# Half of K made inside attention, denominators inverted over 8 partitions, V tiles and the first u columns earlier

## What was changed

K tiles are numbered by head pair first (hp = u // 4) instead of by tokens first. The first eight (heads 0 to 3) are made in the bridge; the other eight inside iterations 1 to 5 of attention, in the two spare accumulator banks that also make later queries, and VectorE copies both of their halves. The V tiles use other banks, start when the last scan is done, and scores 0 to 2 stand between V tiles in TensorE's order. The four Q blocks of the bridge get banks and buffers of their own. The sum and the output of group 3 of the recurrent part move into iteration 0 of attention. Denominators: one row of 512 is spread by DMA to 8 partitions x 64, inverted there, stored to DRAM and broadcast by DMA to 64 partitions; the scaling is done one iteration later. The x tiles for the output projection are requested inside attention (two after iteration 26, two after the spread of iteration 31), and the last iteration's inversion and scaling stand between blocks of the output projection. For the second sequence, the first 128 u columns of w_in are loaded into a buffer of their own two blocks earlier, the u matmuls and the first gates move ahead, and the exponentials of group 0 come before the last square of y; gelu comes ahead of the square roots. The loads of w_uq move.

```diff
     K_BANK = (1, 3, 5, 1, 3, 2, 5, 4)
+    K_SLOT = {1: {1: 8, 2: 9}, 2: {2: 10}, 3: {1: 11, 2: 12}, 4: {2: 13}, 5: {1: 14, 2: 15}}
...
 # SyncE
+            def spread_den(s, it):
+                b = it % 2
+                e.wait_ge(*CPY.at(s, it))
+                e.dma_start(out=dsp[b][0:8, :], in_=yo_a[b][64:65, :].rearrange("p (a b) -> p a b", a=8)).then_inc(*DSP[b].tick(s, it))
+            def store_den(s, it):
+                b = it % 2
+                e.wait_ge(*RDN.at(s, it))
+                e.dma_start(out=den_d[b:b + 1, :].rearrange("p (a b) -> (p a) b", a=8), in_=drc[b][0:8, :]).then_inc(*DRO[b].tick(s, it))
+            def broadcast_den(s, it):
+                b = it % 2
+                e.wait_ge(*DRO[b].at(s, it))
+                if it >= 2:
+                    e.wait_ge(*YM.at(s, it - 2))
+                e.dma_start(out=rden[b][0:64, :], in_=den_d[b:b + 1, :].to_broadcast([64, 512])).then_inc(*DBC[b].tick(s, it))
...
-                e.wait_ge(*SMM.at(s, NU - 1))
-                for blk in range(4):
-                    e.dma_start(out=xr[blk][:, :], in_=x[s, tk(blk), :]).then_inc(*XRD[blk].tick(s, blk))
+                for it in range(31):
+                    spread_den(s, it)
+                    store_den(s, it)
+                    broadcast_den(s, it)
+                    if it == 26:
+                        load_xr(s, 0)
+                        load_xr(s, 1)
+                spread_den(s, 31)
+                load_xr(s, 2)
+                load_xr(s, 3)
...
 # TensorE, bridge
-                q_head(s, 0)
...
-                for u in range(NB):
-                    v_mm(s, u)
-                    if u < 2:
-                        q_tail(s, 2 + u)
-                    k_mm(s, u)
...
-                score(s, 0)
-                score(s, 1)
+                k_mm(s, 0)
+                q_transpose(s, 0)
+                k_mm(s, 1)
+                q_transpose(s, 1)
+                k_mm(s, 2)
+                k_mm(s, 3)
+                q_transpose(s, 2)
+                k_mm(s, 4)
+                v_mm(s, 0)
+                v_mm(s, 1)
+                k_mm(s, 5)
+                v_mm(s, 2)
+                k_mm(s, 6)
+                v_mm(s, 3)
+                q_transpose(s, 3)
+                v_mm(s, 4)
+                k_mm(s, 7)
+                for v in range(5, NB):
+                    v_mm(s, v)
+                    if v == 7:
+                        e.wait_ge(*KPED.at(s, 7))
+                        e.wait_ge(*QTE.at(s, 3))
+                        e.wait_ge(*KEA.at(s, 5))
+                        score(s, 0)
+                    if v == 9:
+                        e.wait_ge(*KEA.at(s, 7))
+                        e.wait_ge(*KEV.at(s, 7))
+                        score(s, 1)
+                    if v == 12:
+                        score(s, 2)
...
 # TensorE, attention(s, u)
-                if u == first or u == first + 2:
-                    later_q_mm(s, it, (u - first) // 2)
+                if u == first:
+                    later_q_mm(s, it, 0)
+                if u == first + 2 - it % 2:
+                    if k_slot(it, 1) is not None:
+                        later_k_mm(s, it, 1)
+                    else:
+                        later_q_mm(s, it, 1)
+                if u == first + 3 and k_slot(it, 2) is not None:
+                    later_k_mm(s, it, 2)
...
 # VectorE
-            def den_recip(s, it, half):
-                cols = slice(half * 256, (half + 1) * 256)
-                e.reciprocal(out=rden[0:64, cols], in_=yo_a[64:128, cols]).then_inc(*RDN.tick(s, it, half))
+            def den_recip(s, it):
+                e.wait_ge(*DSP[it % 2].at(s, it))
+                if it >= 2:
+                    e.wait_ge(*DRO[it % 2].at(s, it - 2))
+                e.reciprocal(out=drc[it % 2][0:8, :], in_=dsp[it % 2][0:8, :]).then_inc(*RDN.tick(s, it))
...
-                for it in range(33):
+                for it in range(32):
                     if it > 0:
                         pv_copy(s, it - 1)
-                        if it == 32:
-                            group_ms(s, 0)
-                        den_recip(s, it - 1, 0)
                     later_q_half(s, it, 0)
+                    if it == 0:
+                        lru_sum(s, 3)
+                    later_k_evacuate(s, it, 1)
                     if it > 0:
-                        den_recip(s, it - 1, 1)
+                        den_recip(s, it - 1)
                     later_q_half(s, it, 1)
-                    if it > 0:
-                        pv_scale(s, it - 1)
+                    if it == 0:
+                        lru_out(s, 3)
+                    later_k_evacuate(s, it, 2)
+                    if it > 1:
+                        pv_scale(s, it - 2)
+                pv_copy(s, 31)
+                group_ms(s, 0)
...
 # ScalarE, second sequence: group 0 ahead of the last y_square
                     lru_tanh(s, 0, 0, 1)
+                    lru_exp(s, 0, 0, 0)
+                    lru_exp(s, 0, 0, 1)
...
 # GpSimd, token slot 12 of the second sequence
                         e.wait_ge(*DNM.at(s - 1, 10, 1))
-                        load_w_uq(s)
+                        e.dma_start(out=w_u0e[:, :, :], in_=w_in_v[:, :, 0:128]).then_inc(*WU0.tick(s))
```

More of the change, by code:

```diff
@@ L144, in emit_program @@
     hd = [sb(f"hd{i}", R + (145408, 173056)[i], F32, [T]) for i in range(2)]
+    hl = [sb(f"hl{i}", R + 40960 + 8192 * i, F32, [T]) for i in range(2)]
     QT = [sb(f"QT{i}", R + 57344 + 8192 * i, BF16, [8, 512]) for i in range(2)]
@@ L149, in emit_program @@
     yTm = sb("yTm", R + 73728, BF16, [4, T])
-    qst = [sb(f"qst{i}", R + (36352, 191488, 184320)[i], BF16, [8, 96]) for i in range(3)]
-    qt1 = [sb(f"qt1{i}", R + (37888, 193024, 185856)[i], F32, [8, 32]) for i in range(3)]
-    qt2 = [sb(f"qt2{i}", R + (38912, 194048, 186880)[i], F32, [8, 32]) for i in range(3)]
+    QST_AT = (36352, 65536, 69120, 72704)
+    qst = [sb(f"qst{i}", R + QST_AT[i], BF16, [8, 96]) for i in range(4)]
+    qt1 = [sb(f"qt1{i}", R + QST_AT[i] + 1536, F32, [8, 32]) for i in range(4)]
+    qt2 = [sb(f"qt2{i}", R + QST_AT[i] + 2560, F32, [8, 32]) for i in range(4)]
     PT = [sb(f"PT{i}", R + 173056 + 3072 * i, BF16, [3, 512]) for i in range(3)]
-    rden = sb("rden", R + 182272, F32, [512])
-    yo_a = sb("yo_a", R + 184320, F32, [512])
+    rden = [sb(f"rden{i}", R + (182272, 191488)[i], F32, [512]) for i in range(2)]
+    yo_a = [sb(f"yo_a{i}", R + (184320, 194560)[i], F32, [512]) for i in range(2)]
+    dsp = [sb(f"dsp{i}", R + 193536 + 256 * i, F32, [64]) for i in range(2)]
+    drc = [sb(f"drc{i}", R + 194048 + 256 * i, F32, [64]) for i in range(2)]
     NHALF = 8 * 4 * NB
@@ L289, in emit_program @@
     RDN = sig("den_recip")
+    DSP = [sig(f"den_spread{i}", 16) for i in range(2)]
+    DRO = [sig(f"den_row_out{i}", 16) for i in range(2)]
+    DBC = [sig(f"den_broadcast{i}", 16) for i in range(2)]
     YM = sig("ym_done")
@@ L513, in u_mm @@
                 for k in range(8):
-                    i = e.matmul(bank(t), w_in_f[:, k, c * 128:(c + 1) * 128], xnT[:, NTILE - 1 - t, k, :], start=k == 0, stop=k == 7)
+                    w = w_u0e[:, k, :] if s > 0 and c == 0 else w_in_f[:, k, c * 128:(c + 1) * 128]
+                    i = e.matmul(bank(t), w, xnT[:, NTILE - 1 - t, k, :], start=k == 0, stop=k == 7)
                 i.then_inc(*FU.tick(s, c, t))
@@ L551, in lru_gates, with q_mm @@
                     i.then_inc(*GTM.tick(s, c, p, it, gi))
[L553 to L556, removed]
+            def q_mm(s, blk):
+                if blk == 0:
+                    e.wait_ge(*GG.at(s, 3, 3))
+                    e.wait_ge(*WUQ.at(s))
                 for n in range(2):
+                    if blk >= 2 and n == 0:
+                        e.wait_ge(*TAN.at(s, 3, 1, 1, blk - 2))
                     for k in range(2):
-                        i = e.matmul(bank(2 * (blk % 2) + n)[:, 0:384], cqT[:, k, tk(blk)], w_uq_b[:, k, n * 384:(n + 1) * 384], start=k == 0, stop=k == 1)
+                        i = e.matmul(bank(2 * blk + n)[:, 0:384], cqT[:, k, tk(blk)], w_uq_b[:, k, n * 384:(n + 1) * 384], start=k == 0, stop=k == 1)
                     i.then_inc(*QMM.tick(s, blk, n))
             def v_mm(s, v):
+                if v == 0:
+                    e.wait_ge(*SCN.at(s, 3, 1, 1))
                 if v >= 2:
@@ L565, in v_mm, with q_transpose @@
                 else:
-                    e.wait_ge(*TAN.at(s, 3, 1, 1, 0))
-                i = e.matmul(bank(4 + v % 2), ckvT[:, tk(v)], w_ukv_b[:, 512:1024], start=True, stop=True)
+                    e.wait_ge(*QNP.at(s, 3, v))
+                i = e.matmul(bank(6 + v % 2), ckvT[:, tk(v)], w_ukv_b[:, 512:1024], start=True, stop=True)
                 i.then_inc(*VMM.tick(s, v))
-            def q_tail(s, blk):
-                e.wait_ge(*QPE.at(s, blk, 1))
[L572 to L576, removed]
+            def q_transpose(s, blk):
+                if blk < 3:
```

(102 more changed lines are left out.)

173 lines of the change are left out of this document (95 added, 78 removed).

## The computation

```python
proj = rms_norm(x) @ w_in            # lru_x 512, lru_g 512, q_lat 256, kv_lat 128, k_rope 32
# recurrent part, 512 wide
xc = depthwise_conv(lru_x, 4 taps)
r, i = sigmoid(gates(xc))            # block-diagonal 64x64, two directions
a = exp(-8 * r * softplus(-lam)); u = sqrt(1 - a*a) * (i * xc)
y_lru = gelu(lru_g) * (scan_forward(a, u) + scan_backward(a, u))
# attention, 8 heads: q and k are 64 + 32 (rope) wide, v is 64 wide
q = rms_norm(q_lat) @ w_uq; k_nope, v = rms_norm(kv_lat) @ w_ukv
y_mla = softmax(q @ k.T / sqrt(96)) @ v
h = x + concat(rms_norm(y_lru), rms_norm(y_mla)) @ w_o
u = depthwise_conv(rms_norm(h) @ w_up, 3 taps); g, val = split(u)   # 2 x 2816
out = rms_norm(h + (silu(g) * val) @ w_down)
```

## Where the time went without the edit

| | before |
|---|---|
| time, median of 3 runs | 2039.9 us (2037.4 to 2042.83) |
| profiled execution, its time | 2050.12 us |
| its span on the slowest core (core 3) | 2048.8 us |
| PE busy, share of the span | 1847.7 us, 90% |
| DVE (VectorE) busy | 1502.0 us, 73% |
| ACT (ScalarE) busy | 1258.1 us, 61% |
| mean granted clock of core 3 | 0.946 |

### One profiled run, no edit

How to read it: one execution, slowest core, us unless ns; L and a number is a source line. 1 busy time by engine, 2 the same in 40 slices (tenths; PEclk the granted TensorE clock), 3 DMA queues, 4 the chain that set the end, 5 groups by cost and what they waited for, 6 DMA issues and landing times.

```text
span 2048.8 us, 27142 instructions; the slowest of 8 cores (2026.6 to 2048.8 us)
## 1 busy us (share of the span) xinstructions
PE 1847.7 (90%) x9024; PEld 830.0 (41%) x9024; DVE 1502.0 (73%) x1505; ACT 1258.1 (61%) x1299; POOL 391.4 (19%) x584
## 2 busy tenths in 40 slices
PE   5676499999999999999996758999989999999998
PEld 2322244443444444444542223444344444444443
DVE  3789868776978898844546996788687988986322
ACT  4699799997444444413438988999935444443110
POOL 4400301232211111102330012023231111110100
PEclk9887799999999999999998878999999999999987
DMA  9200100021945565547560001000274554452332
GB/s 238 36 1 0 31 1 1 1 42 47 272 72 53 58 62 56 53 98 207 155 111 26 0 1 32 1 1 1 42 216 145 62 62 52 57 62 47 123 103 82
DMA packets 134967, 138.85 MB, mean 68 GB/s; under 512 B 97840, under 2 KB 104752, under 8 KB 134832
## 3 DMA queue, kind: packets, MB, share of 16 engines
q0 software_dynamic: 109728, 47.07, 20.5%
q1 hardware_dynamic: 25104, 90.05, 13.7%
HBM read 148.50 MB, written 33.55 MB: 89 GB/s over the span
## 4 chain that ended last, share of the span: by engine, by line
PE 75%; issue 6%; ACT 6%; DVE 6%; DMA 3%; POOL 2%; DVEq 0%; SPq 0%; ACTq 0%; POOLq 0%
PE ps L692 30%; PE ps L708 13%; PE ps L623 11%; PE ps L640 11%; PE ps L526 3%; PE ps L514 2%; DVE h1t L1294 2%; DMA w_in_f<-w_in 1%; PE ps L549 1%; DMA xt<-x 1%; PE ps L484 1%; ACT ra L923 1%; ACT a L945 1%; DMA hr<-out 1%; PE ps L606 1%
## 5 line engine op out<-in xcount | busy, mean ns | idle before, releaser
L692 PE MATMUL ps<-hnT,wupb 128*128 128x512 bf16 x2816 | 608.8, 379 | 2.7 <-ACT hnT L985 2.7
L975 ACT ACTIVATE PT<-ps 128x1536 bf16<-128x1536 f32 x342 | 467.4, 1475 | 15.5 <-PE ps L623 11.2
L692 PEld LDWEIGHTS ps<-hnT,wupb 128*128 128x128 bf16 x2816 | 275.2, 98 | 333.9 <-issue 3.0
L994 ACT ACTIVATE acc<-ps,CST 128x1024 f32<-128x1024 f32 x176 | 211.3, 1200 | 265.7 <-PE ps L692 265.7
L623 PE MATMUL ps<-QT,KT 96*128 96x512 bf16 x1024 | 279.5, 381 | 6.2 <-DVE KT L1240 4.5
L640 PE MATMUL ps<-PT,VA 128*128 128x512 bf16 x1024 | 279.2, 381 | 0.0
L1316 DVE SCALAR_TENSOR_TENSOR acc<-ps,CST,acc 128x1023 f32<-128x1023 f32 (+1 forms) x176 | 225.3, 1280 | 51.8 <-ACT acc L994 47.2
L1320 DVE SCALAR_TENSOR_TENSOR acc<-ps,CST,acc 128x1023 f32<-128x1023 f32 (+1 forms) x176 | 225.9, 1283 | 19.1 <-DVE acc L1316 0.9
L1251 DVE RECIPROCAL rden<-yo_a 64x256 f32<-64x256 f32 x128 | 220.9, 1737 | 7.1
L1039 ACT ACTIVATE ysq<-yo 128x1024 bf16<-128x1024 f32 x32 | 33.8, 1056 | 217.7 <-DVE yo L1340 217.7
L1619 POOL DMA_DIRECT2D wupb<-w_up x88 | 78.0, 894 | 467.0 <-PE ps L692 418.7
(11 more groups left out here) (165 smaller groups left out, 2311.8 us busy)
## 6 DMA issues: line engine op xcount, KB each, us to landing
wupb<-w_up POOLq DMA_DIRECT2D x88, 256.0 KB, 6.1
xt<-x SPq DMA_DIRECT2D x32, 512.0 KB, 8.4
xr<-x SPq DMA_DIRECT2D x32, 512.0 KB, 7.0
out<-h1t SPq DMA_DIRECT2D x32, 512.0 KB, 4.3
hr<-out SPq DMA_DIRECT2D x32, 512.0 KB, 5.5
out<-yo SPq DMA_DIRECT2D x32, 512.0 KB, 3.3
wdbA<-w_down POOLq DMA_DIRECT2D x22, 256.0 KB, 7.6
wdbB<-w_down POOLq DMA_DIRECT2D x18, 256.0 KB, 7.6
```

What stands on the lines that cost most here:

```text
L692: i = e.matmul(bank(part * 4 + t), wupb[j % 2][:, k, part * 128:(part + 1) * 128], hnT[:, k, t * 512:(t + 1) * 512], start=k == 0, stop=k ...
L975: e.activation(out=PT[u % 3][:, 0:n, :], in_=PS[:, 3 * (u % 2):3 * (u % 2) + n, :], func=AF.Exp).then_inc(*EXPD.tick(s, u))
L994: i = e.activation(out=acc[part][:, hf * HT:(hf + 1) * HT].rearrange("p (a b) -> p a b", a=2), in_=PS[:, part * 4 + hf * 2:part * 4 + hf * ...
```

## Measured

Faster: a run takes 0.72% less time than it did.

The changed kernel takes 2025.04 us (median of 5 runs, 2022.41 to 2028.4) against 2038.9 us before on the same chip: a ratio of 0.9928, 95% interval 0.9906 to 0.9949, 13.9 us less. The profiled execution took 2025.04 us, its slowest core (core 5) 2023.2 us. That of before took 2050.12 us: its slowest core spent 166.00 us in the last 704 matmuls of the down projection, at a mean granted clock of 0.90 from 1880 us on, where most other cores spent 151.96 (core 5 at 0.99). Ratios leave out executions in which one die ran at a visibly lower granted clock, such as one of 2283.01 us at 0.82 to 0.83.

What follows compares the result with a forecast made beforehand. The prediction took attention as bound by TensorE, the output projection by VectorE, and no engine as full in the bridge. Its terms were 2039.9 - 22 + 6 - 7 - 2 = 2015 us, range 2000 to 2032.

Steps and rivals of the forecast that it cites:

- The bridge: Between recurrent part and attention: eight K tiles ahead instead of 16, first PV near 249, 10 to 12 us per sequence, 22 in all.
- first exp near 242 us: In the bridge: ScalarE's q rescaling, table, q copies and K copies added up, first exp near 242 instead of 256.9.
- K inside attention: In attention: eight added K matmuls and their waits on VectorE cost about 3 us per sequence, minus 6.
- The denominators' DMAs fit into an iteration: In attention: the denominators' three DMAs should fit in an iteration of 7.5 us.
- the reciprocals were off the path: In attention: 107 us of VectorE reciprocals come off a path that is not the limit, freeing time for K copies.
- The way to slower: In attention: VectorE waits for denominators' DMAs, TensorE for its copies, 1 us in each of 64 iterations, 2065 us; slower 0.08.
- The output projection: After attention: bound by VectorE, gains about 1 us in each sequence.
- Between the sequences: TensorE's 4.15 us wait for the first w_in columns goes, reordered exponentials give about 3 more: plus 7.

## Review

### Why the prediction was right in direction and too large in size

The forecast was 2015 us, 25 us of gain; the time was 2025.04, 14 us of gain. The main cause of the gain is the order of the work, in the bridge between the recurrent part and attention (18 us in two sequences) and between the sequences (8 to 10 us). Most of what took it back is the half of K made inside attention (10 us in two sequences) and the inversion of the last denominators by DMA (2.8 us on the mean of the cores, 7.6 on the slowest).

**The bridge: 22 us forecast, 18 found, for another reason than was given.** The first matmul of scores by V (the first PV) moved from 34.2 to 25.1 us after ScalarE's first rescaling of q, 9.1 us in a sequence. The forecast gave the credit to eight K tiles instead of 16. That step failed: with all 16 K tiles made in the bridge and the rest of the change kept, the first PV came 25.1 to 26.3 us after the rescaling, and iteration 0 of attention ended no later on the whole (33.8 and 34.7 us after the rescaling in the two sequences, against 34.6 and 34.3 with eight, means of the cores). The cause shown for most of it is that VectorE makes the rope products of all four Q blocks ahead of the last two scans: with those of blocks 2 and 3 alone put back between and behind these scans, the first PV came at 31.45 us on seven of eight cores, 6.3 us later, and the kernel lost about 10 us. The forecast added up ScalarE's operations without waits and came to a first exp near 242 us; it came at 242.81. But before the change ScalarE had waited 3.16 and 4.57 us in this stretch for transposed q, and the forecast gave no reason why these waits should go. The ropes gave it, so that its end came out within about 2 us is partly luck. The remaining 2.8 us up to 34.2 were not isolated; Q banks and buffers of their own and V tiles in an order of their own are what is left. Moving the recurrent output into attention was not it: with that put back, the first PV came at 24.6 us.

**K inside attention: 3 us per sequence forecast, 5.0 measured.** Iterations 1 to 5 went from 37.37 to 42.37 us. With these K tiles left out they took 37.14 us, with all K in the bridge 37.33, and that kernel took 2017.92 us, 7 us less than the change. The forecast took eight matmuls and short waits; the trace shows 3.1 us more work and 2.0 us of idle time on a TensorE that had had almost none.

**The denominators' DMAs fit into an iteration, and the reciprocals were off the path: right for 26 iterations of 32.** Iterations 6 to 31 took 193.47 us before and 192.74 after, although VectorE was rid of 90 us of reciprocals in a sequence. With all denominators inverted directly on VectorE again these iterations took the same time, but iterations 1 to 5, in which VectorE also copies K, took 44.18 us instead of 42.4: there the new route saves 1.8 us. The way to slower that was feared, 1 us per iteration by VectorE's waits for the round trips, did not occur: VectorE waited 35.2 us for the denominators' DMAs in one sequence's attention, time that it had to spare.

**The output projection: 1 us of gain in each sequence forecast, 2.1 and 0.7 us of loss measured (means of the eight cores; 4.8 and 2.8 on the slowest).** This is the step with the wrong sign. The forecast priced the move by VectorE's work and gave no price to the transfers of the last iteration, which have no iteration behind them to hide in. There they meet x tiles and outputs of 512 KB and columns of w_up: the 2 KB store took 9.2 us to land, the broadcast 7.5 us, and on the slowest core VectorE waited 1.5 us for the broadcast and 4.3 us for projections that had come late, where before it waited 1.1 us for projections alone. With the last iteration's inversion put back on VectorE, in the 3.4 us in which it otherwise waits for the group scales, the stretch from the first group sums to the long run of up tiles was 84.7 us on all cores whose rows show it, against 85.3 to 89.9 with the DMAs, and the kernel took 2020.88 us. The Trainium skill, DMA: Bandwidth & Descriptors, section "Issuing engines are not separate DMA queues", says that all transfers of a core run on the same 16 DMA engines and interleave, whichever engine issued them. The rows agree, with 2.8 us for the median broadcast inside attention and 7.5 us for the one beside these loads and stores.

**Between the sequences: 7 us forecast, 8 to 10 measured.** With that part put back the kernel took 2035.03 us, 10 us more than the change (8.6 by the ratios), and the stretch from the last up tile of the first sequence to the first q rescaling of the second took 7.9 us more on the mean of the cores. TensorE's wait of 4.15 us for the u columns is gone as forecast; the rest, put at 3 us for the exponentials ahead of the last square, came to 4 to 6 us, and which of the reordered gates, exponentials and gelu gave it was not isolated.

The terms add up, roughly. On the mean of the eight cores of the two profiled executions the bridge gave 19.2 us, the stretch between the sequences 8.2 and iterations 6 to 31 0.8; K took 10.1, the output projection 2.8 and iteration 0 0.3. That leaves 15.0 us, against 13.9 by the run times. From the slowest core before to the slowest after it is 11.7, leaving out the last down projection, where the former ran at a lower clock.

Two numbers of the forecast do not follow from its own rows. It had VectorE copying V and K until 254.2 us, but the last V copies ended at 254.8 and the last K copy at 255.5. And 1 us in each of 64 iterations on top of 2015 is 2079, not the 2065 that it gave for the way to slower.

### What to carry to other kernels

Work that moves from a bridge into a stage where one engine is full is paid there in full, with its waits; it earns only if the bridge then really ends earlier, so look first for what the bridge's last event waits for. Put small operations that other engines wait for ahead of long ones in an engine's program order: here two Q blocks' rope products cost the first PV 6.3 us when they stood between and behind two scans. A small transfer on the chain is priced at the traffic of the place where it ends up, and the last pass of a pipelined chain, which has nothing to hide behind, deserves its own route.

### What the runs showed of the hardware

GpSimd's rope additions of 128x128 took 0.46 us each when all eight ran ahead of VectorE's scans, and 2.31 and 2.57 us beside a sum and the output product before the change; in the run with two blocks' ropes put back, one took 2.50 us beside a scan, and those after the last scan 0.46. The scans kept their 2.35 us. The Trainium skill, SBUF — State Buffer, section "SBUF: two separate sides", says that VectorE and GpSimd share a port pair as an exclusive lock, which a VectorE operation with two operands in SBUF also takes against a GpSimd operation that reads SBUF. The scans, the sum and the product read at least two operands from SBUF and the additions read theirs there, and the rows agree with it.

TensorE's granted clock was low at the start of attention. Windows of 240 to 258 us after the change, first core 5, then core 6 (us, busy us of PE, PEld, DVE, ACT and POOL, the granted clock, the DMA share, GB/s):

```profile
240.00:258.00 18.00, 14.64 (x36) 4.85 (x37) 9.32 (x14) 8.15 (x8) 0.00 (x0) 0.53 0.00 0
```

```profile
240.00:258.00 18.00, 15.46 (x75) 6.81 (x76) 13.54 (x20) 13.95 (x11) 2.84 (x2) 1.00 0.01 1
```

On core 5 the clock was 0.53, nearly all of that stretch at the level of 1.2 GHz, and groups of three score matmuls took 1.44 to 1.49 us; from 258 to 270 us it was 1.00, the level of 2.4 GHz, and they took 0.81. In the 24 us ahead, TensorE had been busy for 14.4. On core 6 the clock was 1.00 in the same 18 us, and its first PV came 22.2 us after the first rescaling instead of 25.1; in the 24 us that end as long after its first rescaling TensorE had been busy for 14.1. Before the change (core 3) the clock was 0.53 from 260 to 264 us, right behind the first PV, and 1.00 from 264 to 270.

The low level is paid in iteration 0 too: from the first PV to the copy of its result it took 9.0 to 10.7 us on the seven cores whose first PV came at 25.1, 7.6 on core 6, and 9.1 to 10.0 before the change. Whether a first PV that comes earlier meets the low level for longer no run isolated. It can also last beyond iteration 0: with the last inversion put back on VectorE, iterations 1 to 5 took 47.5 us on two cores at a granted clock of 0.86, and 42.4 to 42.5 on the other six at 1.00.
